# One root for two norms, and other places for the compression steps between the two blocks of a hybrid model

### What does this kernel compute?

```python
def rmsnorm(x, g):
    xf = x.astype(jnp.float32)
    y = xf * lax.rsqrt(jnp.mean(xf * xf, axis=-1, keepdims=True) + EPS)
    return (y * g.astype(jnp.float32)).astype(x.dtype)

x = first_block(...)              # its last line: return rms_norm(x, norm_final)
for i in range(DEPTH_2):          # 2 layers: x is 512 x 1024, EPS = 1e-6
    h = rmsnorm(x, mix_norm)      # so in layer 0 a norm of a norm
    z = h @ w_in                  # queries, keys, values, gates

def compress_blocks(t, tok, pos, w1, w2):   # once for keys, once for values
    blocks = t[:, tok] + pos[:, None, :].astype(t.dtype)
    flat = blocks.transpose(0, 1, 3, 2, 4).reshape(B, n_cmp, G, L * dh)
    return jax.nn.gelu(flat @ w1) @ w2
```

### Which lines change?

In layer 0 the two norms get one root: VectorE forms mean((x w)^2) + EPS (mean(x^2) + EPS) from both sums, ScalarE takes its square root, and one reciprocal gives RR. The root of the first norm (RF), its reciprocal and the eight final-norm multiplies come later, at tiles 4 and 5 to 12. The compression steps run behind the tiles listed in BESIDE instead of behind every tile from 2 on. The blocks for keys are prepared at tile 2 and used from tile 4 on, those for values prepared at tile 11 and used from tile 13 on. What is left of the steps runs between the four weights of the token projections.

```diff
@@ -547,6 +547,7 @@
 
         PLAIN = (1, 14, 15, 16, 17)
         ROPED = [j for j in range(18) if j not in PLAIN]
+        BESIDE = (2, 4, 6, 7, 9, 11, 12, 13, 14, 16, 17)
         SC = float(np.float32(96.0) ** np.float32(-0.5))
 
         def gate(qb, n):
@@ -636,7 +637,7 @@
                 if j == n - 1:
                     PS.let("ss", tag)
 
-            def proj_tok(tag, name, g0, lhs, hk, cols, idx=()):
+            def proj_tok(tag, name, g0, lhs, hk, cols, idx=(), beside=iter(())):
                 banks = [bank(tag, c, hold=True) for c in range(4)]
                 ng = len(lhs) // 2
                 for kg in range(ng):
@@ -654,6 +655,7 @@
                             ins = MM(b[:, 0:cols], x[0][:, cs], lo[:, k, 0:cols], start=False, stop=end)
                         ins.then_inc(*up("pe", tag, kg, c))
                     here("pe", "w", w)
+                    next(beside, None)
                 for c in range(4):
                     here("pe", tag, c)
                     PS.let(tag, c)
@@ -1056,8 +1058,8 @@
 
 
             def compress(l):
+                yield
                 for n in range(2):
-                    yield
                     acc = bank("kc", l, n, hold=True)
                     for lg in range(4):
                         w = W.take(("kc", l, n, lg), "w1" + "kv"[n], (l, lg), 4)
@@ -1113,17 +1115,15 @@
                         total(LN[st], 2 if l == 0 else 1)
                     if j - 1 in ROPED:
                         rope_swap(st, j - 1, "swap32" if j - 1 == 13 else "swap64")
-                    if j >= 2:
+                    if j in BESIDE:
                         next(steps, None)
-                for _ in steps:
-                    pass
                 b = bank("rt", l)
                 for s in due("pe", ("dve", "R", st)):
                     pe.wait_ge(*s)
                 for c in range(4):
                     ins = TR(b[:, 16 * c:16 * c + 16], RR[0:16, 128 * c:128 * c + 128], C("ident")[0:16, 0:16])
                 ins.then_inc(*up("pe", "rt", l))
-                proj_tok(st + "t", "w_zt", 0, Hx[l], h_of_dve(st), 408, (l,))
+                proj_tok(st + "t", "w_zt", 0, Hx[l], h_of_dve(st), 408, (l,), steps)
                 here("pe", "end", st)
 
             def attend(l, jobs, side):
@@ -1606,13 +1606,11 @@
 
             def total(nm):
                 tag = nm["tag"]
-                for need in due("act", ("pe", "ss", tag, 0)):
-                    act.wait_ge(*need)
                 if tag == "z0":
-                    evac(("ss", tag, 0), RF, ACT.Sqrt, ("rt", tag), scale=1.0 / 1024, bias=EPSC)
                     for need in due("act", ("dve", "ms2")):
                         act.wait_ge(*need)
-                    ACTV(RR, RR, ACT.Sqrt, scale=1.0 / 1024, bias=EPSC).then_inc(*up("act", "rt2", tag))
+                    ACTV(RR, RR, ACT.Sqrt).then_inc(*up("act", "rt", tag))
+                    evac(("ss", tag, 0), RF, ACT.Sqrt, ("rf",), scale=1.0 / 1024, bias=EPSC)
                 else:
                     evac(("ss", tag, 0), RR, ACT.Sqrt, ("rt", tag), scale=1.0 / 1024, bias=EPSC)
 
@@ -1687,11 +1685,14 @@
                     ACTV(cos, ang[2], ACT.Sin, scale=-1.0, bias=HP).then_inc(*up("act", "cos", i))
 
             def compress(l):
-                for n in range(2):
+                def block(n):
                     for need in due("act", ("dve", "kbs", l, n)):
                         act.wait_ge(*need)
                     ACTV(KBp[0], KBx[l], ACT.Copy).then_inc(*up("act", "kb", l, n))
-                    yield
+
+                block(0)
+                yield
+                for n in range(2):
                     for lg in range(4):
                         hi("kc", l, n, lg)
                         if lg < 3:
@@ -1701,6 +1702,8 @@
                     for need in due("act", ("pe", "kc2", l, 0) if n else None):
                         act.wait_ge(*need)
                     evac(("kct", l, n), HD, ACT.Copy, ("hd", l, n), cols=128)
+                    if n == 0:
+                        block(1)
                     yield
                     yield
 
@@ -1720,12 +1723,11 @@
                         for need in due("act", ("dve", "rope", st, j - 2) if j - 2 in ROPED else None):
                             act.wait_ge(*need)
                         evac((st, j), tmp2[j % 2], ACT.Copy, ("cp", st, j), scale=0.125 if 5 <= j < 13 else 1.0)
-                    if j >= 2:
+                    if j in BESIDE:
                         next(steps, None)
-                for _ in steps:
-                    pass
                 for kg in range(4):
                     hi(st + "t", "w", kg)
+                    next(steps, None)
                 for c in range(4):
                     b = PS.of(st + "t", c)
                     for need in due("act", ("pe", st + "t", c), ("dve", "rt", l)):
@@ -2419,26 +2421,19 @@
 
             def root(nm):
                 tag = nm["tag"]
+                if tag == "z0":
+                    for need in due("dve", ("pe", "ss", tag, 0)):
+                        dve.wait_ge(*need)
+                    TS(RR, PS.of("ss", tag, 0), EPS / 1024, EPS * EPS, MUL, ADD).then_inc(*up("dve"))
+                    for need in due("dve", OWN, ("pe", "ss", tag, 1)):
+                        dve.wait_ge(*need)
+                    STT(RR, PS.of("ss", tag, 1), 1.0 / 1024, RR, MUL, ADD).then_inc(*up("dve", "ms2"))
+                    PS.free(("ss", tag, 1), ("dve", "ms2"))
                 for need in due("dve", ("act", "rt", tag)):
                     dve.wait_ge(*need)
-                if tag == "z0":
-                    REC(RF, RF).then_inc(*up("dve"))
-                    for need in due("dve", OWN, ("pe", "ss", tag, 1)):
-                        dve.wait_ge(*need)
-                    TT(RR, PS.of("ss", tag, 1), RF, MUL).then_inc(*up("dve", "ms1"))
-                    PS.free(("ss", tag, 1), ("dve", "ms1"))
-                    for need in due("dve", OWN):
-                        dve.wait_ge(*need)
-                    TT(RR, RR, RF, MUL).then_inc(*up("dve", "ms2"))
-                    for need in due("dve", ("act", "rt2", tag)):
-                        dve.wait_ge(*need)
                 REC(RR, RR).then_inc(*up("dve"))
                 for need in due("dve", OWN):
                     dve.wait_ge(*need)
-                if tag == "z0":
-                    TT(RR, RR, RF, MUL).then_inc(*up("dve"))
-                    for need in due("dve", OWN):
-                        dve.wait_ge(*need)
                 here("dve", "R", tag)
 
             def residual(st, nm):
@@ -2588,12 +2583,15 @@
                     for need in due("dve", OWN):
                         dve.wait_ge(*need)
                     split_lo(KBx[l], KBp, ("act", "kb", l, n), ("dve", "kb", l, n))
-                    yield
+
+                block(0)
+                yield
+                for n in range(2):
                     for lg in range(4):
                         lo("kc", l, n, lg)
-                        if lg < 3:
-                            yield
-                    yield
+                        yield
+                    if n == 0:
+                        block(1)
                     yield
                     b = PS.of("kc2", l, n)
                     for need in due("dve", ("pe", "kc2", l, n)):
@@ -2647,20 +2645,23 @@
                             dve.wait_ge(*need)
                         TT(ZC[j - 13] if j >= 13 else ZT[j], PS.of(st, j), RR, MUL).then_inc(*up("dve", "zc", l, j))
                         PS.free((st, j), ("dve", "zc", l, j))
-                    if l == 0 and j < 8:
+                    if l == 0 and j == 4:
+                        for need in due("dve", ("act", "rf")):
+                            dve.wait_ge(*need)
+                        REC(RF, RF).then_inc(*up("dve"))
+                    if l == 0 and 5 <= j < 13:
                         for need in due("dve", OWN):
                             dve.wait_ge(*need)
-                        STT(Xt[j], Xt[j], P("norm_final", j), RF, MUL, MUL).then_inc(*up("dve", "nx", "nf", j))
-                    if j >= 2:
+                        STT(Xt[j - 5], Xt[j - 5], P("norm_final", j - 5), RF, MUL, MUL).then_inc(*up("dve", "nx", "nf", j - 5))
+                    if j in BESIDE:
                         next(steps, None)
-                for _ in steps:
-                    pass
                 for need in due("dve", ("pe", "rt", l)):
                     dve.wait_ge(*need)
                 VCP(RTC, PS.of("rt", l)[:, 0:64]).then_inc(*up("dve", "rt", l))
                 PS.free(("rt", l), ("dve", "rt", l))
                 for kg in range(4):
                     lo(st + "t", "w", kg)
+                    next(steps, None)
                 for c in range(4):
                     for need in due("dve", ("act", "zt", l, c), OWN):
                         dve.wait_ge(*need)
```

### What does the profiler show before the change?

The page is one execution under the profiler, slowest core; times in us unless marked ns, Lnnn a source line. Parts: engine busy times, 40 slices in busy tenths (PEclk is TensorE's granted clock), DMA queues, the critical chain, the costliest instruction groups (busy, mean ns, idle before and its releaser), DMA issues.

```text
span 4189.2 us, 52040 instructions
## 1 busy us (share of the span) xinstructions
PE 3852.7 (92%) x22090; PEld 3078.0 (73%) x22090; DVE 2187.4 (52%) x3194; ACT 1482.0 (35%) x2507; POOL 134.0 (3%) x160
## 2 busy tenths in 40 slices
PE   7988889879799999998988899999998979999998
PEld 4678568767687688786776687888777758878886
DVE  3865536454543447476556444534564655454345
ACT  3532234223422334343244523322433544232233
POOL 0122100010000000000000000000000000000000
PEclk9999989889899999999999999999999989999999
DMA  3200112102131122322200133233232001322332
GB/s 117 66 7 3 42 61 96 51 31 96 65 116 61 61 96 83 95 85 91 95 22 1 34 96 96 97 95 94 86 103 77 1 16 53 97 95 91 102 89 81
DMA packets 90813, 297.53 MB, mean 71 GB/s; under 512 B 10067, under 2 KB 12627, under 8 KB 90196
## 3 DMA queue, kind: packets, MB, share of 16 engines
q1 hardware_dynamic: 88704, 286.50, 21.4%
q10 hardware_dynamic: 1876, 7.71, 0.5%
HBM read 292.07 MB, written 2.10 MB: 70 GB/s over the span
## 4 chain that ended last, share of the span: by engine, by line
PE 78%; DVE 14%; ACT 5%; issue 2%; POOL 1%; DMA 0%; ACTq 0%; DVEq 0%
PE ps L617 19%; PE ps L618 19%; PE ps L619 19%; PE ps L1140 3%; PE ps L1159 3%; ACT whi L1283 2%; DVE wlo L1917 2%; PE ps L1150 2%; DVE ftm L1948 1%; PE ps L755 1%; PE ps L652 1%; PE ps L654 1%; PE ps L653 1%; PE ps L748 1%; PE ps L760 1%
## 5 line engine op out<-in xcount | busy, mean ns | idle before, releaser
L1917 DVE TENSOR_TENSOR wlo<-wraw,whi 128x1024 fp32r<-128x1024 f32 (+5 forms) x603 | 664.4, 1103 | 1447.9 <-ACT whi L1283 1441.7
L1283 ACT ACTIVATE whi<-wraw 128x1024 fp32r<-128x1024 f32 (+5 forms) x603 | 578.1, 959 | 1471.1 <-PE ps L619 1376.0
L617 PE MATMUL ps<-HH,whi 128*128 128x512 f32 x1816 | 723.1, 398 | 37.4 <-DVE wlo L1917 18.7
L618 PE MATMUL ps<-HL,whi 128*128 128x512 f32 x1816 | 711.5, 392 | 0.0
L619 PE MATMUL ps<-HH,wlo 128*128 128x512 f32 x1816 | 711.2, 392 | 0.0
L617 PEld LDWEIGHTS ps<-HH,whi 128*128 128x128 f32 x1816 | 343.7, 189 | 121.4 <-issue 23.2
L618 PEld LDWEIGHTS ps<-HL,whi 128*128 128x128 f32 x1816 | 343.9, 189 | 75.9 <-issue 5.3
L619 PEld LDWEIGHTS ps<-HH,wlo 128*128 128x128 f32 x1816 | 343.6, 189 | 72.7
L617 PE MATMUL ps<-HBh,whi 128*128 128x512 f32 x752 | 297.9, 396 | 11.2 <-DVE HBl L2418 6.3
L618 PE MATMUL ps<-HBl,whi 128*128 128x512 f32 x752 | 294.3, 391 | 0.0
L619 PE MATMUL ps<-HBh,wlo 128*128 128x512 f32 x752 | 294.2, 391 | 0.0
(11 more groups left out here) (611 smaller groups left out, 6619.7 us busy)
## 6 DMA issues: line engine op xcount, KB each, us to landing
wraw<-in_w_ff SPq DMA_DIRECT2D x88, 512.0 KB, 3.5
wraw<-in_w_bg SPq DMA_DIRECT2D x48, 512.0 KB, 3.4
wraw<-in_ffn_up SPq DMA_DIRECT2D x44, 512.0 KB, 3.3
wraw<-in_w_z SPq DMA_DIRECT2D x36, 512.0 KB, 3.3
wraw<-in_w_gate SPq DMA_DIRECT2D x32, 512.0 KB, 3.3
wraw<-in_w_br SPq DMA_DIRECT2D x32, 512.0 KB, 3.3
wraw<-in_w_rw SPq DMA_DIRECT2D x26, 512.0 KB, 3.3
wraw<-in_w_mam SPq DMA_DIRECT2D x24, 512.0 KB, 3.3
```

What stands on the lines that cost most here:

```text
L617: MM(b[0:m, :], hi[:, k, c0:c0 + m], x[0], start=(start and k == 0), stop=False)
L618: MM(b[0:m, :], hi[:, k, c0:c0 + m], x[1], start=False, stop=False)
L1283: ACTV(W.pair_of(n)[0], W.raw_of(n), ACT.Copy).then_inc(*up("act", "whi", n))
L1917: TT(l, W.raw_of(n), h.bitcast(F32), SUB).then_inc(*up("dve", "wlo", n))
```

### How long did it take before?

| | before |
|---|---|
| time, median of 3 runs | 4190.67 us (4186.12 to 4191.27) |
| the profiled execution's own time | 4191.03 us |
| its span | 4189.2 us |
| PE (matmul) busy | 3852.7 us, 92% |
| DVE busy | 2187.4 us, 52% |
| ACT busy | 1482.0 us, 35% |
| PE on the chain that ended last | 78% |

### What was expected?

TensorE was taken to bound both z projections; 16.0 + 8 + 3.5 + 1 = 28.5 us, less 1.5 us for attention, gave 27 us won: 4163.5 us, 8 in 10 between 4155 and 4173 us.

### What happened to the run time?

Run time went down by 0.93%.

The changed kernel takes 4150.38 us (median of four runs, 4149.07 to 4152.04) against 4190.17 us of the kernel before, measured beside it (median of four runs, 4186.12 to 4191.27): 39.8 us less, a ratio of 0.9907 with an interval of 0.989 to 0.9924.

A forecast was written before the change was run, and what follows sets the result against it.

The forecast's parts named there:

- waits for the gelu's bank: TensorE's waits for HT in the z projections, 8.7 us in four on a full ring of banks: 3.5 us won.
- the block waits: Compression matmuls in both z projections wait for the split blocks (KBl): all four waits vanish, 16.0 us won.
- the half clock behind them: Matmuls behind each wait for the split blocks run at 0.43 us before returning to 0.23 us: 8 us won.
- swap behind the root: First z stage's 4.0 us rope swap wait: a reciprocal goes, a table load and the other root come; about 1 us won.
- attention's first scores: Attention's first scores meet token banks not yet read: 1.5 us lost.
- The other side: Block waits move with their steps; gelu and transposes stop TensorE some 4 us more per layer: 4199 us; slower: 0.02.

### Why was the prediction right in direction and wrong in size?

The change gained 39.8 us where 27 us were forecast. The main cause of the gain is that TensorE no longer stands still in the z projections for the compression: not for the split blocks of keys and values, and not for the gelu (HT), whose PSUM bank the next tile wanted. Taking these two waits out of the kernel before, with no step moved, brought it to 4158.90 us; the new places alone brought it to 4158.50 us; the kernel before took 4187.38 and 4188.53 us beside them. The single root brings the rest, from 4158.50 to 4150.38 us.

The steps that failed are three smaller terms: the forecast left 5.2 us of the waits for the gelu's bank standing, it gave the root 1 us because it put a table load in front of the swap and no half clock behind the old wait, and it took off 1.5 us for attention. The largest items, the block waits and the half clock behind them, came out as forecast.

In the traces the first z stage went from 166.1 to 143.3 us and the second from 156.6 to 141.7 us, 37.7 us in all. Term by term:

| term of the forecast, us won | forecast | measured |
|---|---|---|
| waits for the split blocks | 16.0 | 16.0 |
| half clock behind these waits | 8 | 8.7 |
| waits for the gelu's bank | 3.5 | 6.8 (8.7 to 1.9) |
| swap behind the root | 1 | 2.8 (4.0 to 1.2) |
| half clock behind the root's wait | none | 1.7 |
| attention's first scores | -1.5 | 0 |
| not placed (what is left of 37.7) | | 1.7 |

- **The block waits: right.** One tile more between the block and its first matmul was enough for all four. With the matmuls reading other data, so that they needn't wait, the kernel before fell by 19.4 us, although a new wait of 2.9 us for a weight came up behind VectorE's block work in the first stage.
- **The half clock: right behind the block waits, left out behind the root.** These are the stretches with half clock that the change takes out of the kernel before: behind the root's wait, then behind the four block waits (window, length, busy us of five engines, granted clock, DMA share, GB/s):

```profile
1959.80:1964.00 4.20, 4.20 (x10) 2.83 (x11) 4.13 (x3) 0.88 (x1) 0.00 (x0) 0.59 0.00 0
1979.60:1984.40 4.80, 4.74 (x17) 4.36 (x18) 4.72 (x8) 1.09 (x2) 0.00 (x0) 0.50 0.35 113
2040.10:2045.80 5.70, 5.64 (x19) 5.04 (x20) 4.26 (x6) 1.10 (x2) 0.00 (x0) 0.50 0.28 95
3093.20:3097.20 4.00, 3.91 (x16) 3.62 (x17) 3.74 (x6) 1.00 (x2) 0.00 (x0) 0.57 0.40 133
3153.20:3158.80 5.60, 5.57 (x20) 4.95 (x21) 4.23 (x5) 1.07 (x2) 0.00 (x0) 0.52 0.26 94
```

From one start to the next a tile matmul takes 0.43 us there in place of 0.23 us, a compression matmul 0.21 us in place of 0.12 us. Counted by these starts, the four block waits cost 8.7 us more and the root's wait 1.7 us more. Behind the waits for the gelu the clock stayed full in this trace (1.00 from 2009.5 to 2014.0 us, behind one of 2.9 us). The half clock that is left in the second stage (0.98 over the stage, 0.60 from 3039.0 to 3046.0 us) stands behind waits of 2.1 and 2.5 us in its norm, which both kernels have.
- **The gelu's bank: mechanism right, the remainder mis-sized.** The forecast saw that the seventh bank after the compression's own is that bank again, and left more than half of the 8.7 us to the values' part beside the token projections. There TensorE waits only 1.0 us in each layer. In the kernel before the wait was 2.9 us for keys and 1.5 us for values: the gelu for values needs no table load, as only copies run on ScalarE between the two. With the bank held one tile longer in the kernel before the time fell by 10.7 us (6.3 to 14.2 us), which is not told apart from the 8.7 us of waits.
- **The root: the table load costs nothing.** The forecast counted a table load and the other root as added ahead of the eviction that the swap waits for. The kernel before has the same load, ahead of its first root; in the changed kernel it runs at 1943.30 us, while ScalarE waits for the sum until 1948.72 us. The other root does stand there, for 0.57 us. The swap then waits 1.2 us in place of 4.0 us, and the matmuls behind it stay at full clock. On top of the new places the root is worth 8.1 us, 5.6 us of it in the first stage; alone it gave 3.0 us, not told apart from nothing. There the waits of the first stage fell by 5.4 us, and the granted clock from 0.95 to 0.93 took some 3 us back. Part of that half clock lies ahead of all that the root's edit touches, in a single profile; whether it is scatter stays open.
- **Attention's first scores: no loss.** They meet token banks that are not yet read, as forecast, but the next wait is shorter by as much: 3.0 + 2.4 us before, 3.7 + 1.7 us after.
- **The last steps beside the token projections** were the right place for them: run back to back ahead of the projections they made the changed kernel 6.0 us slower, 4156.34 us. This is not a part of the 39.8 us, as in the kernel before these steps stood behind tiles 14 and 15. The waits differ by only 1.4 us; the token stretch of the first stage fell to a granted clock of 0.92 and lasted 22.7 us in place of 20.7 us. The rest of the 6.0 us was not followed.
- **The other side, slower at 4199 us,** needed the block waits to move along with their steps. They didn't: the blocks are prepared at tile 2 (keys) and 11 (values), and TensorE's first matmul on them comes two tiles later, where it came one tile later before.

Some 2 us between the measured 39.8 us and the 37.7 us of the two stages are within the scatter of runs: against 19 other runs of the kernel before the gain is 38.2 us.

### What carries over to other kernels?

A wait of TensorE for another engine's work can be removed by moving its consumer one tile back, where the order of work allows it. It can be worth more than its own length: here 25.6 us of waits brought 37.7 us, 10.4 us of it from half clock that went with them. In a ring of buffers, count the takes between a buffer's use and its next turn: if the turn comes just after the buffer is let go, the next user waits for the slow reader. Holding it one step longer won 10.7 us here. When a chain gains an instruction, look whether the kernel has it already, and whether it runs in a wait that is there anyway, before it is put into the sum.

### What did the runs show of the hardware?

- **The clock fell behind waits of some microseconds, but the length of the last wait alone doesn't tell when.** In the kernel before, matmuls of 512 columns took 0.43 us in place of 0.23 us for a while behind the waits of 4.0 us (root) and 5.4 us (first block). The granted clock behind the latter, 1979.7 to 1984.0 us, was 0.50, that is 1.2 in place of 2.4 GHz. A wait of 2.90 us for the gelu was followed by full clock there, and by half clock, 0.43 us a matmul, when the single root alone was put in. In that run the clock also fell behind waits of 0.98 and 1.09 us ahead of the norm sums; behind waits of 0.96 and 1.10 us at the same place it stayed full in the kernel before. Behind waits of 1.18 and 0.95 us in the changed kernel it didn't fall. But with the last compression steps ahead of the token projections, it fell behind waits of 1.30 and 0.37 us with two transposes, eight matmuls of small width and four small transposes around them: from 2064.5 to 2068.0 us the granted clock was 0.52, in the stretch as a whole 0.92. Whether the small matmuls have a part in that wasn't tried apart from the waits. The Trainium skill, "TensorE: Matmul & The Clock Gate", Part 1, names the same two levels, as set by how busy TensorE has been; these rows agree on the levels, and on idle time ahead of the lower one.
- **A table load of ScalarE ran ahead of the wait of its instruction.** In the changed kernel, ahead of the root, it took 1.28 us and was over 4.1 us before the square root began. The Trainium skill, "ScalarE: Activation LUTs", section "What ACT_TABLE_LOAD costs", has about 1283 ns for the load, on which the trace agrees, and about 1380 ns of drain besides, which these rows don't show: ahead of the gelu for keys the load began 0.01 us after the instruction in front of it, and the eviction followed 0.02 us behind the load:

```profile
2007.20 1.07 ACT L1283 ACTIVATE whi<-wraw 128x1024 fp32r<-128x1024 f32 x1 [0.73 <-PE ps L1074]
2008.28 1.28 ACT L1309 ACT_TABLE_LOAD   x1
2009.58 0.38 ACT L1309 ACTIVATE HT<-ps 64x256 f32<-64x256 f32 x1
```

- **No load stands ahead of the second gelu,** that for the values, in the same timeline of the changed kernel:

```profile
2061.99 0.88 ACT L1283 ACTIVATE whi<-wraw 128x816 fp32r<-128x816 f32 x1 [0.53 <-PE ps L1074]
2062.78 0.36 ACT L1309 ACTIVATE HT<-ps 64x256 f32<-64x256 f32 x1
```

The Trainium skill, "ScalarE: Activation LUTs", section "Table sets: the hidden batching unit", says that cheap functions such as copy stand in every set; the copies between the two gelus, with no load among them, bear it out.
